# Stacked chunk halves, an earlier root, later sample taps, interleaved output panels and five stores, in a gated four-branch layer on eight cores

## The chip, the cores and the metric

The kernel runs on the 8 cores of one Trainium2 chip, as one program on each. The metric is the time of one execution on the device, in microseconds (us), of the slowest core. Each core has TensorE (PE, matmuls into PSUM), VectorE (DVE), ScalarE (ACT), GpSimd (POOL) and SyncE (SP, which issues the DMAs here); each works through its own queue in order and waits on semaphores.

## The reference, cut to what matters

```python
h = rmsnorm(x, g_pre)
(a_u, a_v, a_z, b_a, b_b, b_z, c_x, c_z, d_b, d_c, d_x, d_z, gate_logits) = split(h @ w_in)
v_n   = layernorm(a_v, ln_v_g, ln_v_b)
out_a = gmlp_spatial(a_u, v_n, w_s, b_s) * silu(a_z)      # chunks of 128 tokens
glu   = b_a * sigmoid(b_b)
cb    = causal_depthwise(concat(conv_state, glu), conv_b_w) + conv_b_bias   # 31 taps
out_b = silu(layernorm(cb, ln_b_g, ln_b_b)) * silu(b_z)
out_c = multiscale_pool(concat(pool_state, c_x)) * silu(c_z)
out_d = d_b * causal_depthwise(concat(short_state, d_c * d_x), conv_d_w) * silu(d_z)
merged = sum over branches of sigmoid(gate) * (out_branch @ w_branch)
x = x + rmsnorm(merged @ w_out, g_post)
```

There are 2048 prompt tokens and 64 sample tokens of 1024 channels; a branch is 512 wide. Besides x the states of the three causal branches and v_n of the sample go out.

## The kernel before

Tokens are divided: a core owns 8 sample and 256 prompt tokens (W = 264), with a halo of 60 tokens ahead of them (NB = 324), and for the spatial mix all 64 sample tokens once more, the chunk (NH = 388). Channels lie on the partitions. All weights stream through seven slots in 104 panels of 128 x 1024, the units `UNITS` (L57 to L67): 8 opening panels BB/BA (the gated unit of the convolution), 4 panels V (the values of the spatial mix), CX/CZ, AU/AZ, then phases of gate panels G and branch panels BR with the panels DC/DX/DB/DZ between, BZ, and 8 output panels O. Phase 0 merges branch C, 1 A, 2 D, 3 B.

Every product is made of three single-pass ones. A factor is split into a rounded part `hi` (ScalarE copies it into fp32r) and a remainder `lo` (the difference, by VectorE for the weights, `low` at L601, and by VectorE or GpSimd for activations); TensorE adds hi*hi, hi*lo and lo*hi (`panel`, L1021). The loops over `UNITS` on the engines follow the same order: ScalarE rounds the weights of unit u + 5, VectorE writes the remainder of unit u + 4, and a matmul of unit u waits for both. Results go through six PSUM banks in a ring; a product that is six places on waits until the bank is free.

The opening panels multiply x with the first gain alone and are scaled afterwards (`scale_first`, L635), so that they need not wait for the norm. Among them TensorE computes the sums of squares (`all_squares`, L979, at the place `R_AT`), GpSimd the power, VectorE a diagonal matrix, and TensorE spreads the root over the partitions (`spread`, L989, at `RB_AT`). A place (u, k) is ahead of step k of 8 in panel u. Then VectorE writes `xs`, the scaled x, ScalarE `h_hi`, and VectorE and GpSimd in turn `h_lo` (L779 to L787, L417). `values` (L1033) multiplies with tokens as the stationary factor: tiles of 128, 128 and 64 tokens against 512 channels.

The 31 taps of the convolution are spread over the program by the list `CONV_STEPS` (L84): ScalarE multiplies (`tap_products`, L492), VectorE adds into two PSUM banks (`conv_tap`, L690). The 8 sample tokens have a path of their own, `conv_sample` (L701). Sum, centre, square and norm of the result follow at units that are counted from the last tap (`SUM_AT` to `LN_AT`). A branch result is rounded by `split_high` (L481) and its remainder made by `split_low` (L404), which the list `SPLITS` places one unit after the result; ScalarE does it after its own work of that unit.

At the end VectorE scales `yg` by the root of the output's norm and adds it to x, half of the groups itself and half through GpSimd (L945 to L956, L455), and SP stores four groups of two channel tiles.

## Time and profile before

| what | value |
|---|---|
| median of 3 runs | 360.88 us (360.77 to 361.32) |
| profiled execution, its time | 361.27 us |
| its span on the slowest core (core 4) | 359.3 us |
| spans of the eight cores | 355.4 to 359.3 us |
| busy, core 4: PE, DVE, ACT, POOL | 94%, 77%, 58%, 13% of the span |
| mean granted clock of TensorE, core 4 | 0.979 |

The span reaches from a core's first to its last instruction; the time has about 2 us more around it. Rows of a trace begin with the start in us from the span's start and the duration; "x3" stands for three instructions in one row, whose duration is then that of all three. In brackets stands how long the engine was idle before, and which instruction on which line released it. The engine is PE, DVE, ACT or POOL as named above; "DVEq" is VectorE's sequencer. A matmul of 264 columns is shown with some 0.28 us, while the next one starts 0.12 us later: they are pipelined, and their pitch is what counts.

### The profile page before, as it was taken

Reading aid. Unit: us, or ns where it says so; the run is one execution under the profiler, and the core shown is the slowest. Engines: PE = TensorE matmul, PEld = TensorE weight load, DVE = VectorE, ACT = ScalarE, POOL = GpSimd, SP = SyncE. Lnnn points to the kernel's source line nnn. Section 1 sums busy time; section 2 is a strip of 40 time slices with the busy share of each in tenths; the row PEclk is TensorE's granted clock in tenths of the full one; section 3 lists DMA queues with packets and bytes.
Section 4 is the critical chain, followed back from the end, with each engine's and each line's share of the span. In section 5 each row is a group of like instructions: output and inputs, shape, how many; then the busy total and the mean of one; then the engine's idle time right before and its main releaser. Section 6 shows DMA issues by size and latency. Waiting matters only on the chain.

```text
span 359.3 us, 6754 instructions; the slowest of 8 cores (355.4 to 359.3 us)
## 1 busy us (share of the span) xinstructions
PE 338.6 (94%) x2594; PEld 330.4 (92%) x2594; DVE 278.4 (77%) x412; ACT 209.4 (58%) x357; POOL 46.7 (13%) x56
## 2 busy tenths in 40 slices
PE   6999899999889999999999999999999999898970
PEld 6899787999889999999999999999999999898970
DVE  2746989999898787779989989889875657686435
ACT  3961476534544788886677688887454655454110
POOL 0001531032523000000000100000000002152002
PEclk9699999999999999999999999999999999999995
DMA  7998533455425465555555575555554555452003
GB/s 166 321 286 238 178 116 120 128 166 175 163 73 177 155 199 189 177 178 175 176 176 178 177 208 175 192 172 189 172 190 159 170 187 179 144 192 104 0 0 120
DMA packets 18191, 59.66 MB, mean 166 GB/s; under 512 B 1968, under 2 KB 3376, under 8 KB 18160
## 3 DMA queue, kind: packets, MB, share of 16 engines
q1 hardware_dynamic: 18160, 59.24, 51.3%
q8 instruction: 20, 0.33, 0.4%
q14 instruction: 11, 0.09, 0.1%
HBM read 57.83 MB, written 1.40 MB: 165 GB/s over the span
## 4 chain that ended last, share of the span: by engine, by line
PE 71%; DVE 13%; DVEq 6%; DMA 3%; issue 2%; POOL 2%; ACT 1%; ACTq 0%; SPq 0%
PE acc L1029 68%; DVE w_lo L605 4%; DMA xa<-in_x_t 2%; DVEq L670 1%; POOL mg_lo L412 1%; DVE xs L780 1%; DMA w_raw<-in_w_all 1%; DVEq L641 1%; DVEq L688 1%; DVE win L669 1%; PE pair L1054 1%; DVEq L699 1%; DVE xa L956 1%; DVE scaled L640 1%; DVE v_n L811 1%
## 5 line engine op out<-in xcount | busy, mean ns | idle before, releaser
L1029 PE MATMUL acc<-h_hi,w_hi 128*128 128x264 f32 (+2 forms) x544 | 155.8, 286 | 1.4 <-DVEq L688 1.4
L1029 PE MATMUL acc<-h_hi,w_lo 128*128 128x264 f32 (+2 forms) x544 | 155.2, 285 | 0.0
L1029 PE MATMUL acc<-h_lo,w_hi 128*128 128x264 f32 (+2 forms) x544 | 155.1, 285 | 0.0
L605 DVE TENSOR_TENSOR w_lo<-w_raw,w_hi 128x1024 fp32r<-128x1024 f32 x102 | 127.8, 1262 | 8.6 <-issue 0.8
L468 ACT ACTIVATE w_hi<-w_raw 128x1024 fp32r<-128x1024 f32 x102 | 107.2, 1055 | 30.7 <-DMA w_raw<-in_w_all 29.0
L1029 PEld LDWEIGHTS acc<-h_hi,w_hi 128*128 128x128 f32 x544 | 102.3, 188 | 1.8 <-DVE w_lo L605 1.6
L1029 PEld LDWEIGHTS acc<-h_lo,w_hi 128*128 128x128 f32 x544 | 102.4, 188 | 0.1
L1029 PEld LDWEIGHTS acc<-h_hi,w_lo 128*128 128x128 f32 x544 | 102.3, 188 | 0.0
L502 ACT ACTIVATE tap<-glu,col 128x256 f32<-128x256 f32 x120 | 50.9, 497 | 4.0 <-DVEq L833 1.6
L698 DVE TENSOR_TENSOR pair<-pair,tap 128x1024 f32<-128x1024 f32 x29 | 35.6, 1228 | 5.0 <-ACT tap L502 3.9
L1029 PE MATMUL acc<-out_hi,w_hi 128*128 128x264 f32 x128 | 36.4, 284 | 1.0 <-POOL out_lo L412 1.0
L1029 PE MATMUL acc<-out_hi,w_lo 128*128 128x264 f32 x128 | 36.3, 284 | 0.0
L1029 PE MATMUL acc<-out_lo,w_hi 128*128 128x264 f32 x128 | 36.2, 283 | 0.0
L412 POOL TENSOR_TENSOR out_lo<-res,out_hi 128x264 fp32r<-128x264 f32 x16 | 14.9, 934 | 126.2 <-ACT out_hi L490 126.2
L1029 PE MATMUL acc<-xg_hi,w_hi 128*128 128x324 f32 x64 | 21.9, 342 | 3.9 <-DVE w_lo L605 1.7
L1029 PEld LDWEIGHTS acc<-out_hi,w_hi 128*128 128x128 f32 x128 | 24.1, 188 | 1.2 <-POOL out_lo L412 1.2
L1029 PEld LDWEIGHTS acc<-out_lo,w_hi 128*128 128x128 f32 x128 | 24.1, 188 | 0.0
L1029 PEld LDWEIGHTS acc<-out_hi,w_lo 128*128 128x128 f32 x128 | 24.0, 188 | 0.0
L1029 PE MATMUL acc<-xg_hi,w_lo 128*128 128x324 f32 x64 | 20.7, 323 | 0.0
L1029 PE MATMUL acc<-xg_lo,w_hi 128*128 128x324 f32 x64 | 20.6, 321 | 0.0
L479 ACT ACTIVATE sig<-acc,col 128x264 f32<-128x264 f32 x24 | 11.4, 474 | 14.5 <-PE acc L1029 14.5
L1029 PE MATMUL acc<-mg_hi,w_hi 128*128 128x264 f32 x64 | 18.5, 289 | 1.2 <-POOL mg_lo L412 1.1
(146 smaller groups left out, 398.4 us busy)
## 6 DMA issues: line engine op xcount, KB each, us to landing
w_raw<-in_w_all SPq DMA_DIRECT2D x102, 512.0 KB, 3.6
out_y_t<-xa SPq DMA_DIRECT2D x4, 264.0 KB, 2.6
w_raw<-in_w_all SPq DMA_DIRECT2D x4, 256.0 KB, 8.0
xa<-in_x_t SPq DMA_DIRECT2D x3, 325.0 KB, 7.4
lnv<-in_lnv_rows SPq DMA_DIRECT2D x1, 512.0 KB, 9.3
col<-in_cols SPq DMA_DIRECT2D x1, 370.0 KB, 11.0
xa<-in_x_t SPq DMA_DIRECT2D x2, 162.5 KB, 4.3
bsx<-in_bs_rows SPq DMA_DIRECT2D x1, 272.0 KB, 7.4
```

Of the source, the lines that this page charges most:

```text
L412: pool.tensor_tensor(lo[:, c, :], src, f(hi)[:, c, :], ALU.subtract).then_inc(res_lo_done, 1)
L468: act.activation(w_hi[s][:, :], w_raw[s][:, :], ACT.Copy).then_inc(w_hi_done, 1)
L479: return act.activation(sig[:, SIG[key] % SIGS, 0:n], src, ACT.Sigmoid, bias=bias)
L502: ins = act.activation(tap[:, t % 2, c, :], glu[:, c, at:at + PT], ACT.Copy, scale=c1("conv_w", c * CK + t))
L605: dve.tensor_tensor(w_lo[s][:, :], w_raw[s][:, :], f(w_hi[s]), ALU.subtract).then_inc(w_lo_done, 1)
L640: dve.tensor_tensor(scaled[:, u % SCALED, :], bank(UNITS[u], NB), x_sum[:, 0:NB], ALU.mult).then_inc(scaled_ready, 1)
L641: dve.drain().then_inc(free(UNITS[u]), 1)
L669: dve.tensor_tensor(dst[:, 2 * d - 1:CL], src[:, 2 * d - 1:CL], src[:, d - 1:CL - d], ALU.add)
L670: dve.drain()
L688: dve.drain().then_inc(free(job), 1)
L698: dve.tensor_tensor(dst, conv_ps, tap[:, t % 2, :, :], ALU.add).then_inc(tap_used, 1)
L1029: ins = pe.matmul(bank(key, n), wt[s][:, wk], part[:, k, c0:c0 + n], start=(k == 0 and m == 0), stop=(k == nk - 1 and m == 2))
```

## The change

Five edits, and what follows from them:

- The chunk leaves `h_hi` and `h_lo` (388 columns become 324) and has a tile of its own, `h_chunk`, with the rounded 64 tokens beside their remainders, 128 columns. In `values` one matmul with `w_hi` then makes both hi*hi (partitions 0 to 63) and lo*hi (64 to 127), and one with `w_lo` adds hi*lo. ScalarE copies the lower half out (`v_low`), and VectorE adds it. In the last values panel the chunk comes first.
- `R_AT`, `RB_AT`: the squares' product stands ahead of step 6 of panel 2 instead of step 2 of panel 3, the spreading ahead of step 4 of panel 3 instead of step 1 of panel 4. VectorE's remainders of weight panels 5, 6 and 7 move behind the chunk's scaling and into the loop over `h_lo`.
- Each values panel has one tap instead of 1, 2 and 1; one gate panel more has one; `conv_sample` moves to gate panel 4 of phase 1. What is counted from the last tap moves by one unit.
- The first two output panels are interleaved: steps 0 to 5 of O0, 0 to 5 of O1, then 6 and 7 of each. After AZ, DZ and BZ ScalarE rounds the branch result ahead of its own work of the next unit (`AT_ONCE`).
- The tail has five parts of 2, 2, 1, 2 and 1 channel tiles; GpSimd adds three, VectorE two, whose scaled values lie in PSUM.

VectorE's queue between the root and the first gated product, before (`w_lo` is a weight remainder, one for each panel; the first row is that of panel 4, the second last that of panel 7):

```order
L605 TENSOR_TENSOR w_lo_65<-w_raw_58,w_hi_72 128x1024
L618 TENSOR_SCALAR r_in<-pair 97x4
L631 TENSOR_TENSOR diag<-col,r_col 97x388
L605 TENSOR_TENSOR w_lo_66<-w_raw_59,w_hi_73 128x1024
L771 COPY x_sum<-pair 128x324
...
L776 TENSOR_TENSOR xs<-xs,pair 128x8x64
L605 TENSOR_TENSOR w_lo_67<-w_raw_60,w_hi_74 128x1024
L780 SCALAR_TENSOR_TENSOR xs<-xa,pair 128x324 x3
L784 TENSOR_TENSOR h_lo<-xs,h_hi 128x388
...
L787 TENSOR_TENSOR h_lo<-xs,h_hi 128x388
L640 TENSOR_TENSOR scaled<-acc,x_sum 128x324
L605 TENSOR_TENSOR w_lo_61<-w_raw_54,w_hi_68 128x1024
L605 TENSOR_TENSOR w_lo_62<-w_raw_55,w_hi_69 128x1024
```

and after, from the diagonal on:

```order
L651 TENSOR_TENSOR diag<-col,r_col 97x388
L790 COPY x_sum<-pair 128x324
...
L795 TENSOR_TENSOR xs<-xs,pair 128x8x64
L625 TENSOR_TENSOR w_lo_67<-w_raw_60,w_hi_74 128x1024
L800 SCALAR_TENSOR_TENSOR xs<-xa,pair 128x324 x3
L806 TENSOR_TENSOR h_lo<-xs,h_hi 128x324
L800 SCALAR_TENSOR_TENSOR xs<-xa,pair 128x324
L625 TENSOR_TENSOR w_lo_68<-w_raw_61,w_hi_75 128x1024
...
L625 TENSOR_TENSOR w_lo_62<-w_raw_55,w_hi_69 128x1024
L809 TENSOR_TENSOR h_lo<-xs,h_hi 128x324
L810 TENSOR_TENSOR h_chunk<-xs,h_chunk 128x8x64
L660 TENSOR_TENSOR scaled<-acc,x_sum 128x324
```

The remainder that stood between the diagonal and the broadcast's first use now stands behind the chunk's scaling, two stand inside the loop, and the chunk's remainder is new.

VectorE's queue in the values panels, before:

```order
L693 TENSOR_SCALAR pair<-glu,col 128x256 x4
L605 TENSOR_TENSOR w_lo_67<-w_raw_60,w_hi_74 128x1024
L698 TENSOR_TENSOR pair<-pair,tap 128x1024
L706 TENSOR_TENSOR tap_prod<-glu,col 128x992
L708 TENSOR_REDUCE cb<-tap_prod 128x4x8
L710 TENSOR_TENSOR cb<-cb,col 128x4x8
L698 TENSOR_TENSOR pair<-pair,tap 128x1024
L605 TENSOR_TENSOR w_lo_61<-w_raw_54,w_hi_68 128x1024
L698 TENSOR_TENSOR pair<-pair,tap 128x1024
L605 TENSOR_TENSOR w_lo_62<-w_raw_55,w_hi_69 128x1024
L800 MEMSET v_in 128x3
```

and after:

```order
L713 TENSOR_SCALAR pair<-glu,col 128x256 x4
L625 TENSOR_TENSOR w_lo_68<-w_raw_61,w_hi_75 128x1024
L718 TENSOR_TENSOR pair<-pair,tap 128x1024
L625 TENSOR_TENSOR w_lo_62<-w_raw_55,w_hi_69 128x1024
L718 TENSOR_TENSOR pair<-pair,tap 128x1024
L625 TENSOR_TENSOR w_lo_63<-w_raw_56,w_hi_70 128x1024
L824 TENSOR_TENSOR acc<-acc,v_low 64x512
L828 MEMSET v_in 128x3
```

The three instructions of the sample taps and one tap are gone from here, and the sum of the chunk's halves is new.

The diff, cut to its core:

```diff
-R_AT, RB_AT = (3, 2), (4, 1)
+R_AT, RB_AT = (2, 6), (3, 4)
...
 PRODUCT_AT = {AT["CX", 0, 2] + 2 * c + 1: c for c in range(CT)}
-CONV_STEPS = [u for u, (n, ph, i) in enumerate(UNITS) if n in ("DC", "DB") or (n == "G" and (ph < 2 or (ph, i) < (2, 3)))]
-CONV_STEPS = [AT["V", 0, r] for r in (0, 1, 1, 2)] + CONV_STEPS
+CONV_STEPS = [u for u, (n, ph, i) in enumerate(UNITS) if n in ("DC", "DB") or (n == "G" and (ph < 2 or (ph, i) < (2, 4)))]
+CONV_STEPS = [AT["V", 0, r] for r in range(3)] + CONV_STEPS
+SAMPLE_AT = AT["G", 1, 4]
...
+AT_ONCE = ("AZ", "DZ", "BZ")
...
+Y_PARTS = [(0, 2), (2, 4), (4, 5), (5, 7), (7, 8)]
+Y_POOL = 3
+Y_STORES = (0, 1, 3, 2, 4)
...
-    h_hi = sb("h_hi", [P, KT, NH], F32R)
+    h_hi = sb("h_hi", [P, KT, NB], F32R)
-    h_lo = sb("h_lo", [P, KT, NH], F32R)
+    h_lo = sb("h_lo", [P, KT, NB], F32R)
+    h_chunk = sb("h_chunk", [P, KT, 2 * DEC], F32R)
...
-        for g in (0, 2, 1, 3):
-            sp.wait_ge(y_ready[g], 1)
-            sp.dma_start(y_t[:, 2 * g:2 * g + 2, :], x[:, 2 * g:2 * g + 2, OWN:NB]).then_inc(stored, 16)
-        sp.wait_ge(stored, 16 * (KT // 2))
+        for n in Y_STORES:
+            m = slice(*Y_PARTS[n])
+            sp.wait_ge(y_ready[n], 1)
+            sp.dma_start(y_t[:, m, :], x[:, m, OWN:NB]).then_inc(stored, 16)
+        sp.wait_ge(stored, 16 * len(Y_PARTS))
...
-        for g in range(KT // 4):
-            pool.wait_ge(y_scaled, g + 1)
-            m = slice(2 * g, 2 * g + 2)
-            pool.tensor_tensor(x[:, m, OWN:NB], x[:, m, OWN:NB], yg[:, m, :], ALU.add).then_inc(y_ready[g], 1)
+        for n in range(Y_POOL):
+            pool.wait_ge(y_scaled, n + 1)
+            m = slice(*Y_PARTS[n])
+            pool.tensor_tensor(x[:, m, OWN:NB], x[:, m, OWN:NB], yg[:, m, :], ALU.add).then_inc(y_ready[n], 1)
...
         act.wait_ge(cols_loaded, 16)
+        act.wait_ge(xs_chunk_ready, 1)
+        act.activation(h_chunk[:, :, 0:DEC], xs[:, :, NB:NH], ACT.Copy).then_inc(chunk_hi_done, 1)
             act.wait_ge(xs_ready, k + 1)
-            act.activation(h_hi[:, k, :], xs[:, k, :], ACT.Copy).then_inc(h_hi_done, 1)
+            act.activation(h_hi[:, k, :], xs[:, k, 0:NB], ACT.Copy).then_inc(h_hi_done, 1)
                 high(u + HI_AHEAD)
+            if u and UNITS[u - 1][0] in AT_ONCE:
+                for item in SPLITS[u - 1]:
+                    split_high(item)
+            if (name, i) == ("V", KT // 2 - 1):
+                act.wait_ge(v_low_done, 1)
+                act.activation(v_low[:, :], bank(("V", 0, CHUNKS), WB)[DEC:2 * DEC, :], ACT.Copy).then_inc(v_low_ready, 1)
...
                                    scale=c1("ln_g", c)).then_inc(ln_sig_ready, 1)
-            for item in SPLITS.get(u - 1, ()) if u - 1 != AT["BR", 3, KT // 2 - 1] else ():
+            for item in SPLITS.get(u - 1, ()) if UNITS[u - 1][0] not in AT_ONCE and u - 1 != AT["BR", 3, KT // 2 - 1] else ():
...
                     conv_tap(t)
-                    if t == 1:
-                        conv_sample()
+            if u == SAMPLE_AT:
+                conv_sample()
...
         diagonals("R", NH)
-        low(5)
...
         dve.tensor_tensor(xs[:, :, chunk], xs[:, :, chunk], r_bc[:, chunk].unsqueeze(1).to_broadcast([P, KT, DEC]), ALU.mult)
-        low(6)
-        dve.drain()
+        dve.drain().then_inc(xs_chunk_ready, 1)
+        low(5)
+        LOWS = {3: 6, 7: 7}
                                      ALU.mult).then_inc(xs_ready, 1)
+            if k in LOWS:
+                low(LOWS[k])
                 dve.wait_ge(h_hi_done, k - 1)
-                dve.tensor_tensor(h_lo[:, k - 2, :], xs[:, k - 2, :], f(h_hi)[:, k - 2, :],
+                dve.tensor_tensor(h_lo[:, k - 2, :], xs[:, k - 2, own], f(h_hi)[:, k - 2, :],
         dve.wait_ge(h_hi_done, KT - 1)
-        dve.tensor_tensor(h_lo[:, KT - 2, :], xs[:, KT - 2, :], f(h_hi)[:, KT - 2, :], ALU.subtract).then_inc(h_lo_dve, 1)
+        dve.tensor_tensor(h_lo[:, KT - 2, :], xs[:, KT - 2, own], f(h_hi)[:, KT - 2, :], ALU.subtract).then_inc(h_lo_dve, 1)
+        dve.tensor_tensor(h_chunk[:, :, DEC:2 * DEC], xs[:, :, chunk], f(h_chunk)[:, :, 0:DEC],
+                          ALU.subtract).then_inc(chunk_lo_done, 1)
...
+                chunk_v = bank(("V", 0, CHUNKS), WB)[0:DEC, :]
+                dve.wait_ge(v_low_ready, 1)
+                dve.tensor_tensor(chunk_v, chunk_v, v_low[:, :], ALU.add)
+                dve.drain()
...
             if u == 1:
-                low(READY - 2)
...
         dve.wait_ge(side_done, SIDE["YB"] + 1)
-        for g in range(KT // 2):
-            m = slice(2 * g, 2 * g + 2)
-            dve.tensor_tensor(yg[:, m, :], yg[:, m, :], bank("YB").unsqueeze(1).to_broadcast([P, 2, W]),
-                              ALU.mult).then_inc(y_scaled, 1)
-            if g >= KT // 4:
-                dve.drain()
-                dve.tensor_tensor(x[:, m, OWN:NB], x[:, m, OWN:NB], yg[:, m, :], ALU.add).then_inc(y_ready[g], 1)
+        for n, part_ in enumerate(Y_PARTS):
+            m, k = slice(*part_), part_[1] - part_[0]
+            spread_bank = bank("YB").unsqueeze(1).to_broadcast([P, k, W])
+            if n < Y_POOL:
+                dve.tensor_tensor(yg[:, m, :], yg[:, m, :], spread_bank, ALU.mult).then_inc(y_scaled, 1)
+            else:
+                scaled_y = pair[:, :, 0:W] if k == 2 else bank("SPARE").unsqueeze(1)
+                dve.tensor_tensor(scaled_y, yg[:, m, :], spread_bank, ALU.mult)
+                dve.drain()
+                dve.tensor_tensor(x[:, m, OWN:NB], x[:, m, OWN:NB], scaled_y, ALU.add).then_inc(y_ready[n], 1)
...
-        def panel(key, s, k0, nk, hi, lo, c0, n, ready=None):
-            bank_free(key)
-            for k in range(nk):
+        def panel(key, s, k0, nk, hi, lo, c0, n, ready=None, ks=None):
+            ks = ks or range(nk)
+            if 0 in ks:
+                bank_free(key)
+            for k in ks:
                                     stop=(k == nk - 1 and m == 2))
-            ins.then_inc(acc_done, 1)
+            if nk - 1 in ks:
+                ins.then_inc(acc_done, 1)
-            tiles = [slice(OWN + ST + t * P, OWN + ST + (t + 1) * P) for t in range(CHUNKS)] + [slice(NB, NH)]
-            for t, cols_ in enumerate(tiles):
+            last = r == KT // 2 - 1
+            def tile(t):
                 key = ("V", 0, t)
+                cols_ = slice(OWN + ST + t * P, OWN + ST + (t + 1) * P)
                     bank_free(key)
-                n = cols_.stop - cols_.start
                 for kk in range(2):
-                    if t == 0:
-                        h_ready(2 * r + kk)
+                    h_ready(2 * r + kk)
                     for m, (part, wt) in enumerate([(h_hi, w_hi), (h_hi, w_lo), (h_lo, w_hi)]):
-                        ins = pe.matmul(bank(key, WB)[0:n, :], part[:, 2 * r + kk, cols_], wt[s][:, wk],
-                                        start=(r == 0 and kk == 0 and m == 0),
-                                        stop=(r == KT // 2 - 1 and kk == 1 and m == 2))
+                        ins = pe.matmul(bank(key, WB), part[:, 2 * r + kk, cols_], wt[s][:, wk],
+                                        start=(r == 0 and kk == 0 and m == 0), stop=(last and kk == 1 and m == 2))
+                return ins
+            def chunk():
+                key = ("V", 0, CHUNKS)
+                if r == 0:
+                    bank_free(key)
+                    pe.wait_ge(chunk_lo_done, 1)
+                for kk in range(2):
+                    k, wk = 2 * r + kk, slice(kk * WB, (kk + 1) * WB)
+                    def lows():
+                        pe.matmul(bank(key, WB)[0:DEC, :], h_chunk[:, k, 0:DEC], w_lo[s][:, wk], start=False, stop=False)
+                    if k:
+                        lows()
+                    ins = pe.matmul(bank(key, WB), h_chunk[:, k, :], w_hi[s][:, wk], start=(k == 0), stop=(k == KT - 1))
+                    if not k:
+                        lows()
+                return ins
+            if not last:
+                tile(0)
+                tile(1)
+                ins = chunk()
+            else:
+                chunk().then_inc(v_low_done, 1)
+                tile(0)
+                ins = tile(1)
...
+        LATE = 6
...
-            if u >= HALVED:
+            if u >= HALVED and u != AT["O", 0, 1]:
...
-                panel((name, ph, i), s, 0, KT, mg_hi, mg_lo, 0, W, before)
+                if i == 0:
+                    panel((name, ph, 0), s, 0, KT, mg_hi, mg_lo, 0, W, before, range(0, LATE))
+                    pe.wait_ge(w_lo_done, u - HALVED + 2)
+                    for ks in (range(0, LATE), range(LATE, KT)):
+                        if ks.start:
+                            panel((name, ph, 0), s, 0, KT, mg_hi, mg_lo, 0, W, before, ks)
+                        panel((name, ph, 1), (u + 1) % SLOTS, 0, KT, mg_hi, mg_lo, 0, W, None, ks)
+                elif i > 1:
+                    panel((name, ph, i), s, 0, KT, mg_hi, mg_lo, 0, W, before)
                     keep_clock(FILL.get((u, k), 0))

```

## Rows read from the trace of the kernel before

**Rows 1.** Waits of TensorE: who for whom, us in total, times, longest.

```profile
PE acc L1029 <- DVE w_lo L605: 1.7, 1, 1.7
...
PE acc L1010 <- DVE t_left L854: 1.4, 1, 1.4
```

**Rows 2.** Chain that ended last, in order of time (start us, us, what).

```profile
31.25 0.50 DVE x_sum L771
...
102.88 0.39 PE acc L1010 x2
...
306.07 0.48 ACT gate L570
...
308.08 7.95 PE acc L1029 x63
...
325.79 20.75 PE acc L1029 x168
```

**Rows 3.** Timeline of TensorE, opening panels and first values panel.

```profile
24.06 0.32 PE L1029 MATMUL acc<-xg_hi,w_hi 128*128 128x324 f32 x1
...
25.86 1.45 PE L985 MATMUL pair<-ones_dm,x_sq 128*97 128x1 f32 x16
...
30.40 0.81 PE L994 MATMUL pair<-diag,ones 97*128 97x388 f32 x2
...
49.69 0.39 PE L1046 MATMUL acc<-w_hi,h_hi 128*64 128x512 f32 x1
...
51.09 0.40 PE L1046 MATMUL acc<-w_hi,h_hi 128*128 128x512 f32 x1
```

**Rows 4.** Timeline of VectorE, from the root to the values panels.

```profile
27.43 0.16 DVE L618 TENSOR_SCALAR r_in<-pair 97x4 f32<-97x4 f32 x1 [4.75 <-PE pair L985]
...
29.24 1.22 DVE L605 TENSOR_TENSOR w_lo<-w_raw,w_hi 128x1024 fp32r<-128x1024 f32 x1
...
33.23 0.69 DVE L776 TENSOR_TENSOR xs<-xs,pair 128x512 f32<-128x512 f32 x1
...
36.55 0.56 DVE L784 TENSOR_TENSOR h_lo<-xs,h_hi 128x388 fp32r<-128x388 f32 x1
...
40.28 0.93 DVE L787 TENSOR_TENSOR h_lo<-xs,h_hi 128x388 fp32r<-128x388 f32 x1
...
41.75 2.54 DVE L605 TENSOR_TENSOR w_lo<-w_raw,w_hi 128x1024 fp32r<-128x1024 f32 x2
...
51.90 1.70 DVE L605 TENSOR_TENSOR w_lo<-w_raw,w_hi 128x1024 fp32r<-128x1024 f32 x1
...
61.43 1.19 DVE L706 TENSOR_TENSOR tap_prod<-glu,col 128x992 f32<-128x992 f32 x1
...
64.22 1.23 DVE L698 TENSOR_TENSOR pair<-pair,tap 128x1024 f32<-128x1024 f32 x1
```

**Rows 5.** Timeline of GpSimd, its last remainder of h.

```profile
41.00 1.07 POOL L420 TENSOR_TENSOR h_lo<-xs,h_hi 128x388 fp32r<-128x388 f32 x1 [0.22 <-ACT h_hi L535]
```

**Rows 6.** Timeline of the tail, VectorE and GpSimd.

```profile
351.11 1.93 DVE L952 TENSOR_TENSOR yg<-yg,acc 128x528 f32<-128x528 f32 x3 [0.95 <-PE acc L994]
...
351.89 2.38 POOL L458 TENSOR_TENSOR xa<-xa,yg 128x528 f32<-128x528 f32 x2 [2.20 <-DVE yg L952]
...
353.14 1.70 DVE L956 TENSOR_TENSOR xa<-xa,yg 128x528 f32<-128x528 f32 x1
...
355.54 0.71 DVE L956 TENSOR_TENSOR xa<-xa,yg 128x528 f32<-128x528 f32 x1
```

**Rows 7.** Timeline of TensorE, the last matmuls ahead of two stops.

```profile
306.84 0.28 PE L1029 MATMUL acc<-out_hi,w_lo 128*128 128x264 f32 x1
...
324.45 0.28 PE L1029 MATMUL acc<-mg_hi,w_lo 128*128 128x264 f32 x1
```

**Rows 8.** Timeline of VectorE, the tap ahead of gate panel 5 of phase 1.

```profile
225.29 1.23 DVE L698 TENSOR_TENSOR pair<-pair,tap 128x1024 f32<-128x1024 f32 x1 [0.42 <-ACT tap L502]
```

**Rows 9.** The page's row of the granted clock, 40 equal slices, tenths of full speed.

```profile
PEclk9699999999999999999999999999999999999995
```

More of the change, by code:

```diff
@@ L130 @@
 take_side("YB")
+take("SPARE")
 SIG = {x: n for n, x in enumerate(x for x in UNITS if x[0] in ("BB", "CZ", "AZ", "DZ", "BZ") or (x[0] == "G" and x[1] < 3))}
@@ L295, in build @@
     ln_ready, ln_sig_ready = sem("ln_ready"), sem("ln_sig_ready")
-    y_squared, y_sq_used, y_scaled, y_ready = sem("y_squared"), sem("y_sq_used"), sem("y_scaled"), [sem(f"y_ready{g}") for g in range(KT // 2)]
+    y_squared, y_sq_used, y_scaled = sem("y_squared"), sem("y_sq_used"), sem("y_scaled")
+    y_ready = [sem(f"y_ready{n}") for n in range(len(Y_PARTS))]
     stored, states_ready, states_stored = sem("stored"), sem("states_ready"), sem("states_stored")
```

5 lines of the change are left out of this document (4 added, 1 removed).

## Prediction

> **What bounds the kernel now.** The waits of TensorE come first: none is above 1.7 us, and two that matter lie before 103 us, one on a weight remainder that VectorE writes (1.7 us) and one on a bank that VectorE still reads (1.4 us) [rows 1]. The chain of waits says why: from the root's broadcast at 31.25 us it runs along VectorE, nearly without a break, to the bank that lets TensorE go at 102.88 us [rows 2]. So up to 103 us VectorE sets the pace and TensorE, however little it has to do, ends up waiting for it. From there the chain is TensorE's own matmuls up to the last merge phase, with two stops: at 308.08 us and at 325.79 us [rows 2]. The end is VectorE's scaling, its adds and the stores. The reader should therefore cost each edit on the engine that the chain is on at that place, not on TensorE everywhere.
>
> **The root, sooner.** The product of squares moves ahead of 12 matmuls: it started at 25.86 us, the matmul at its new place at 24.06 us, 1.80 us sooner [rows 3]. VectorE was waiting for it, idle for 4.75 us [rows 4], so all of this is taken up. The broadcast product followed 4.54 us later, in PE's queue; now 18 instead of 21 matmuls lie between, 3 x 0.15 less, so it runs at 24.06 + 4.09 = 28.15 us instead of 30.40 [rows 3]. Its diagonal was done just ahead of 29.24 us [rows 4], 3.4 us after the squares began, and would now be done at about 27.5: it doesn't decide. VectorE goes on 2.25 us sooner, at 29.0 instead of 31.25 us.
>
> Against that, the remainder of panel 5 (1.22 us) ran at 29.24 us in the shadow of the broadcast, and now runs behind the chunk's scaling, on the chain [rows 4]. TensorE wants panel 5 at about 34.2 us (28.15, the broadcast's product, the last 4 of panel 3's 8 steps and panel 4, at 0.45 us a step); it is done near 32.9. The chunk's remainder is a new VectorE instruction of 512 elements, priced like the scaling of the same 512, 0.69 us. In return the four remainders of h lose 64 of 388 columns, 0.08 us each of 0.47 that they hold the queue, and the last of them no longer stands waiting for ScalarE, 0.93 instead of 0.56 us [rows 4]. Together 2.25 - 1.22 - 0.69 + 0.31 + 0.37 = **1.0 us** sooner at the first gated product. That the remainder of panel 7 is made before the chunk's, at about 40 to 40.6 us, takes TensorE's 1.7 us wait at that panel away [rows 1]; it wants it at 41.3.
>
> **The values.** A tile of 64 chunk tokens took six matmuls in 1.40 us, 0.233 each, as much as a full one [rows 3]: stacking makes it four, so 8 x 0.233 = 1.9 us less on TensorE. Alone that is worth nothing at 103 us, since VectorE's queue decides there. VectorE loses the sample taps, 64.22 - 61.43 = 2.79 us, and one tap of 1.23 us with its drain of 0.1 [rows 4], and gains the sum of the two halves, 0.69 us with 0.1 of drain. Net 2.79 + 1.33 - 0.79 = **3.3 us**. The new copy of the low half sits on ScalarE, between TensorE's finish near 57 us and VectorE's arrival near 64, and costs nothing; if VectorE were early, it would cost about 0.6.
>
> So VectorE reaches 103 us 1.0 + 3.3 = 4.3 us sooner. TensorE, by what it no longer does or waits for, could be 1.7 + 1.9 + 1.4 = 5.0 us sooner: it still waits, and 4.3 decides.
>
> **A price that the trace only brackets: VectorE against GpSimd.** Two weight remainders of 1024 elements now stand inside the loop in which GpSimd writes its four remainders of h. Such an instruction took 1.70 instead of 1.23 us beside GpSimd once, and two that began during a GpSimd remainder of 1.07 us took 2.54 us together, so nothing extra [rows 4, 5]. Bounds: 0, and about 1.7 us (each of two weight remainders and a remainder of h held for half of a 1.07 us instruction or a little more). I take 0.6: the mean of the two outcomes, 0.47 and 0, for each of the two, and 0.1 for the remainders of h. The Trainium skill ("SBUF — State Buffer", section "Who interferes with whom") says that a VectorE instruction with two SBUF inputs and a GpSimd instruction that reads SBUF exclude each other for the whole instruction; that speaks for the upper end and against putting the weight remainders there. The trace agrees at the tail, where a VectorE add beside GpSimd's lasted 1.70 instead of 0.71 us [rows 6], and not at 41.75 us. This leaves 4.3 - 0.6 = **3.7 us**.
>
> **Merge phase and output panels.** At 306.84 us TensorE had issued three of four steps of the first merge panel and went on at 308.08 [rows 2, 7]: 1.24 us less a pitch of 0.12 is 1.1 us lost. ScalarE rounded the last branch tile only after its gate of 306.07 us, which waits for TensorE [rows 2]. With the rounding ahead of the gate the tile is ready near 306.1, before TensorE wants it at 307: **1.1 us** gained. At the output panels TensorE issued at 324.45 us and next at 325.79 [rows 2, 7], 1.2 us lost on the last merged tile. Now 18 matmuls of panel 1 stand ahead of that step, 18 x 20.75/168 = 2.2 us [rows 2], so it is covered with some 0.9 us to spare: **1.2 us**. The second panel's weights are waited for 2.2 us sooner than its place, and its remainder is written four units ahead.
>
> **The debt moved to phase 1.** The 2.79 us of sample taps and, from then on, every tap one step later come behind a tap that had 0.42 us of idle time ahead of it, once per three panels [rows 8]. VectorE falls 2.4 us behind and needs over 40 us to recover. TensorE notices only when a bank of a branch panel is wanted again: six banks on, one group of three panels (72 matmuls of 0.12, 8.9 us) less one panel, some 5.9 us. Cost 0 while that holds. The layer norm's products move with its sums by one panel each, so their distance stays.
>
> **The tail.** Before: three double multiplies in 1.93 us from 351.11, an add of 1.70 us held up by GpSimd's two adds (2.38 us), a multiply and an add to 355.54 + 0.71 = 356.25 us [rows 6]. After: three double and one single multiply ahead of the first add (2.3 us), 0.1, 0.71, then a single multiply and add (0.35 + 0.1 + 0.4): 355.1. The adds read PSUM and no longer meet GpSimd, whose three adds end at 351.89 + 2.38 + 0.6 = 354.9. That is 1.2 us sooner; but six of the eight rows are then stored within a microsecond, so the transfers may take part of it. Bounds 0 to 1.2; I take **0.8**.
>
> **The sum.** 3.7 + 1.1 + 1.2 + 0.8 = 6.8 us. The profiled execution took 361.27 us, 0.39 above the median of the runs, 360.88: 354.5 by its own time, **354.1 us** against the median.
>
> **The rivals.**
> 1. VectorE and GpSimd hold each other up fully in the loop, as at 51.90 and 353.14 us [rows 4, 6]: 1.7 instead of 0.6, 1.1 us later, 355.2. Chance 0.17; the row of 41.75 us speaks against it [rows 4]. This is what the rule of the Trainium skill's page on SBUF, cited above, would give.
> 2. No hindrance there, and the tail gains all its 1.2 us: 354.1 - 0.6 - 0.4 = 353.1. Chance 0.13.
> 3. The tail or the output panels give nothing, because stores or the last remainder end as late as before: 0.8 to 1.2 later, up to 355.3. Chance 0.07.
> 4. The change doesn't do what it says in phase 1: the sample taps come back as a bank wait of TensorE. At most 2.4 us, 356.5. Chance 0.04. Against it stands the 5.9 us reserve.
> 5. Slower. The granted clock was 0.6 of full speed in the second slice of the span, behind the first waits for data, and 9 tenths or more in every slice from there to the last but one [rows 9]. If a new wait, say for the diagonal or for the banks of the values, dropped TensorE to its lower level, 1.2 instead of 2.4 GHz, each microsecond at it would cost half; beyond 2 x 6.8 = 13.6 us there the kernel is slower, and all of the values' 64 matmuls (14.9 us, doubled) would give 354.1 + 14.9 = 369. Chance 0.04. Against: the wait of 1.7 us at panel 7 and that of 1.4 us near 103 us left the clock at 9 [rows 1, 9].
>
> **How the numbers follow.** The forecast has 0.55. Its own bounds (hindrance 0 to 1.7, tail 0 to 1.2) give 353.1 to 356.0; rivals 1 to 3 lie within. 0.2 us more above takes in part of rival 4. Below, VectorE's lead may be worth up to 0.7 more, which TensorE could use (5.0 less 4.3), and the two waits that I count without the refill of the pipeline a little: the range is 352.2 to 356.2, and rival 5, half of rival 4 and the tails of the rest lie outside. A measurement of this kernel tells 0.2% (0.7 us) from no change. All cases but 5 are faster by more: 0.95; rival 5 splits by how long the clock stays low: same 0.02, slower 0.03.
>
> **What would show it.** Right: the squares' product within a microsecond of 24 us on that core, no wait of TensorE at panel 7, 16 matmuls of 512 per values panel, TensorE released from its last early wait near 99 us (102.88 less 3.7), still by VectorE; no waits on the last branch tile and on the last merged tile; last VectorE add about 1 us nearer to the broadcast of the tail. Wrong: a wait of TensorE for a weight remainder at panels 5 to 8, one between 103 and 306 us, a clock below full after 20 us, or an early release by something other than VectorE, in which case the 4.3 us was not the term that counted.

## The result, and the profile after

The changed kernel took 354.9 us (median of 9 runs, 353.91 to 356.3) beside 360.21 us of the kernel before (10 runs on the same chips). The ratio is 0.9852, 95% interval 0.9833 to 0.9871: 5.3 us less, 4.6 to 6.0. Forecast were 6.8 us less. The sign and the range held; three terms of the sum were mis-sized. That the time came within 0.8 us of the forecast 354.1 is partly luck: the kernel before was 0.7 us faster in these runs than in those that the forecast started from, and the gain was short by 1.5 us.

The cores start at different times (the squares' product stood between 20.5 and 22.9 us on the eight cores, 22.1 to 25.9 before), because TensorE ran at its lower level for some us on some cores behind the first waits for data (between 8 and 16 us the granted clock was 0.68 and then 0.50 on core 4 of the kernel before, 0.85 and 0.73 on core 6 of the changed one). So here everything is counted from the squares' product, and its own time, for which the prediction wanted about 24 us, tells little: it was 21.07 us on core 4. It now stands 1.80 us of matmuls sooner, so a distance that is 0.61 shorter means 2.4 us gained. "VectorE's second gated product" is `scaled` of panel 1, the one behind the remainders of h, which the prediction calls the first. All are medians of the eight cores' timelines:

| from the squares' product to ... | before | after | forecast for after |
|---|---|---|---|
| the broadcast product | 4.54 | 4.16 | 4.09 |
| VectorE's second gated product | 15.27 | 18.53 | 17.9 |
| the statistics of the values | 43.29 | 42.30 | 41.4 |
| the bank of the second mix freed | 77.02 | 76.41 | 75.1 |
| from there to the tail's first scaling | 248.29 | 245.57 | 246.0 |
| from there to VectorE's last add | 5.14 | 3.92 | 4.0 |
| from there to the end of the span | 3.06 | 3.74 | 3.4 |

So up to the second mix 2.4 us were gained and not 3.7, in the phases 2.7 and not 2.3, at the tail 0.5 and not 0.8.

TensorE's waits after, as [rows 1] of before: what it waits for, total, times, longest.

```profile
PE acc L1061 <- DVEq L661: 1.7, 1, 1.7
PE acc L1040 <- DVE t_left L881: 1.4, 1, 1.4
...
PE acc L1061 <- POOL out_lo L424: 1.1, 1, 1.1
PE acc L1061 <- DVEq L708: 1.0, 1, 1.0
```

The 1.7 us on panel 7's remainder have become 1.7 us on panel 7's bank, which VectorE frees with its second gated product (L661); VectorE still lets TensorE go ahead of the second mix (L881). The wait for the last merged tile is gone on all cores. The one for the last branch tile is left on 2 of 8, this core among them.

The chain of waits after, as [rows 2]: start, us, what.

```profile
29.51 1.23 DVE w_lo L625
...
32.99 1.37 DVE w_lo L625
...
37.25 1.37 DVEq L661
38.62 1.09 DVE h_lo L809
39.71 0.60 DVE h_chunk L810
40.72 0.54 issue
41.26 1.23 DVE w_lo L625
...
93.93 2.53 DVEq L708
...
295.50 4.81 DMA w_raw<-in_w_all
300.33 1.06 ACT w_hi L480
301.78 1.71 POOL out_lo L424
303.54 36.75 PE acc L1061 x300
```

It runs as forecast along VectorE up to the second mix, and now three weight remainders lie on it between 29 and 39 us. (The third is the row at 37.25 us, which the chain puts under VectorE's sequencer, L661; the timeline below shows the remainder there. The row at 93.93 us lies over two more.) The second half shows what the forecast overlooked at the merge phase: the rounding of the branch tile stands behind a weight panel whose transfer landed at 300.3 us.

VectorE's timeline in the loop over h (start, us, line, operation, idle time before it), beside [rows 4].

```profile
32.91 1.45 DVE L625 TENSOR_TENSOR w_lo<-w_raw,w_hi 128x1024 fp32r<-128x1024 f32 x1
...
37.17 1.45 DVE L625 TENSOR_TENSOR w_lo<-w_raw,w_hi 128x1024 fp32r<-128x1024 f32 x1
38.55 1.17 DVE L809 TENSOR_TENSOR h_lo<-xs,h_hi 128x324 fp32r<-128x324 f32 x1
...
41.26 1.23 DVE L625 TENSOR_TENSOR w_lo<-w_raw,w_hi 128x1024 fp32r<-128x1024 f32 x1 [0.54 <-issue]
...
90.06 0.45 DVE L689 TENSOR_TENSOR win<-win 128x279 f32<-128x279 f32 x1 [0.43 <-issue]
```

GpSimd's timeline of the same stretch, beside [rows 5].

```profile
32.25 1.03 POOL L432 TENSOR_TENSOR h_lo<-xs,h_hi 128x324 fp32r<-128x324 f32 x1 [7.13 <-ACT h_hi L549]
33.58 1.52 POOL L432 TENSOR_TENSOR h_lo<-xs,h_hi 128x324 fp32r<-128x324 f32 x1 [0.30 <-ACT h_hi L549]
36.51 1.03 POOL L432 TENSOR_TENSOR h_lo<-xs,h_hi 128x324 fp32r<-128x324 f32 x1 [1.41 <-ACT h_hi L549]
37.84 1.52 POOL L432 TENSOR_TENSOR h_lo<-xs,h_hi 128x324 fp32r<-128x324 f32 x1 [0.30 <-ACT h_hi L549]
```

Read side by side: a weight remainder that starts while GpSimd is at work takes 1.45 instead of 1.23 us, GpSimd's next one, started in turn under it, 1.52 instead of 1.03, and VectorE's remainder of h behind that 1.17 instead of about 0.5. The distance from the broadcast's first use (x_sum) to the second gated product was 9.88 us before and is 13.51 now on all eight cores; two weight remainders more and the chunk's make 2.45 with the savings that the prediction counts, so about 1.2 us of holding up are left (1.0 to 1.1 if counted against e1 below, whose loop is 10.10 us long without these two).

VectorE's and GpSimd's timeline of the tail after, beside [rows 6].

```profile
344.77 1.66 DVE L981 TENSOR_TENSOR yg<-yg,acc 128x528 f32<-128x528 f32 x3 [0.87 <-PE acc L1024]
...
347.13 0.70 DVE L986 TENSOR_TENSOR xa<-xa,pair 128x528 f32<-128x528 f32 x1
...
348.26 0.43 DVE L986 TENSOR_TENSOR xa<-xa,acc 128x264 f32<-128x264 f32 x1
...
345.55 3.08 POOL L470 TENSOR_TENSOR xa<-xa,yg 128x528 f32<-128x528 f32 x3 [2.11 <-DVE yg L981]
```

VectorE's add beside GpSimd's now takes 0.70 us, as it reads its second value from PSUM, where it took 1.70 before; in e7 below, whose scaled values lie in SBUF again, it took 1.71. This part is as forecast.

### The profile page after: what moved, and what is told of

Read it like the earlier page. It is cut to its first block, busy times and chain, and to the rows that moved or that the text cites. A ratio compares the mean times of both kernels' runs of the same rounds, so it can differ in the third digit from the quotient of the medians.

```text
span 352.3 us, 6747 instructions; the slowest of 8 cores (350.4 to 352.3 us)
## 1 busy us (share of the span) xinstructions
PE 332.6 (94%) x2586; PEld 326.1 (93%) x2586; DVE 276.3 (78%) x415; ACT 209.4 (59%) x359; POOL 48.3 (14%) x57
## 4 chain that ended last, share of the span: by engine, by line
PE 72%; DVE 13%; DVEq 6%; DMA 3%; issue 2%; POOL 1%; ACT 1%; ACTq 0%; SPq 0%
PE acc L1061 69%; DVE w_lo L625 4%; DMA xa<-in_x_t 2%; DVEq L690 1%; DMA w_raw<-in_w_all 1%; DVEq L661 1%; DVE xs L800 1%; DVEq L708 1%; DVE win L689 1%; DVEq L719 1%; DVE scaled L660 1%; DVE v_n L839 1%; PE pair L1115 1%; PE acc L1042 1%; POOL out_lo L424 0%
## 5 line engine op out<-in xcount | busy, mean ns | idle before, releaser
L424 POOL TENSOR_TENSOR out_lo<-res,out_hi 128x264 fp32r<-128x264 f32 x16 | 15.7, 984 | 122.0 <-ACT out_hi L502 122.0
L1061 PE MATMUL acc<-xg_hi,w_hi 128*128 128x324 f32 x64 | 21.0, 328 | 4.8 <-DVE w_lo L631 2.5
L1061 PE MATMUL acc<-xg_hi,w_lo 128*128 128x324 f32 x64 | 19.9, 311 | 0.0
L410 POOL TENSOR_TENSOR r_col<-r_in,nhalf 88x3 f32<-88x3 f32 (+1 forms) x3 | 2.7, 905 | 113.7 <-DVEq L645 92.3
```

The source lines that it names most:

```text
L424: pool.tensor_tensor(lo[:, c, :], src, f(hi)[:, c, :], ALU.subtract).then_inc(res_lo_done, 1)
L1061: ins = pe.matmul(bank(key, n), wt[s][:, wk], part[:, k, c0:c0 + n], start=(k == 0 and m == 0), stop=(k == nk - 1 and m == 2))
```

## The experiments

Each is the changed kernel with the edit shown, unless said otherwise. "Product", "statistics" and "bank" are the distances of rows 2 to 4 of the table above, "phases" the fifth, "tail" the sum of the last two.

| kernel | ratio to before (95%) | product | statistics | bank | phases | tail |
|---|---|---|---|---|---|---|
| after | 0.9852 (0.9833 to 0.9871) | 18.53 | 42.30 | 76.41 | 245.57 | 7.66 |
| e1 remainders back | 0.977 (0.9739 to 0.9801) | 15.11 | 39.69 | 73.79 | 245.76 | 7.59 |
| e2 h by VectorE | 0.9848 (0.9814 to 0.9882) | 18.69 | 42.06 | 76.19 | 245.59 | 8.35 |
| e3 unstacked | 0.9787 (0.9765 to 0.9809) | 18.49 | 41.49 | 75.60 | 245.81 | 7.72 |
| e4 sample taps back | 0.9908 (0.9873 to 0.9943) | 18.53 | 45.09 | 78.81 | 245.79 | 7.56 |
| e5 rounding first | 0.9822 (0.9795 to 0.9849) | 18.48 | 42.25 | 76.36 | 245.82 | 7.70 |
| e6 = e1 + e3 | 0.9757 (0.9731 to 0.9783) | 15.05 | 38.84 | 72.93 | 246.43 | 7.57 |
| e7 tail in four | 0.9834 (0.9801 to 0.9866) | 18.52 | 42.28 | 76.37 | 245.50 | 8.12 |
| e8 = e1, root back | 0.9812 (0.9783 to 0.9841) | 15.49 | 40.03 | 74.14 | 245.66 | 7.54 |
| e9 = e1 + e5, root's sum first | 0.9741 (0.9705 to 0.9777) | 15.03 | 39.59 | 73.70 | 245.83 | 7.58 |
| e10 = e9, chunk by GpSimd | 0.970 (0.9663 to 0.9737) | 14.43 | 39.08 | 72.89 | 245.29 | 7.62 |
| e11 output panels plain | 0.9849 (0.9799 to 0.9899) | 18.49 | 42.26 | 76.34 | 247.45 | 7.62 |
| e12 = e10, store by ScalarE | 0.9756 (0.9734 to 0.9779) | 14.43 | 39.09 | 72.87 | 245.65 | 7.69 |

The distances repeat from core to core within about 0.15 us but for single cores; the ratios, each from other runs of the kernel before, are far coarser. Where they disagree, the distances are what is read.

**e1, the weight remainders back in their places.**

```diff
         diagonals("R", NH)
+        low(5)
...
-        low(5)
-        LOWS = {3: 6, 7: 7}
+        low(6)
...
-            if k in LOWS:
-                low(LOWS[k])
...
             if u == 1:
+                low(READY - 2)
                 low(READY - 1)
```

> Undoes one part of the change: the remainders of weight panels 5, 6 and 7 stand again behind the diagonal, behind the chunk's scaling and behind the second gated product. In the changed kernel the second gated product begins 18.5 us after the squares' product began, the statistics of the values 42.3 us after it, and the bank of the second mix is freed 76.4 us after it (median of eight cores). Theory 1, VectorE's queue is the chain up to that bank and GpSimd's remainders of h hold VectorE up in the loop by 1.4 us: panel 5's remainder goes back into the shadow of the broadcast (1.2 us), the 1.4 us of hindrance go, so the statistics stand at 39.9 us and the bank at 74.0 us, and the time is 2.4 us below that of the changed kernel (ratio to the kernel before about 0.978). Theory 2, TensorE needs these remainders that early: its waits at panels 5 to 7 come back, the values start as late as before, and the bank stays at 76.0 to 76.8 us, ratio 0.985.

Theory 1 held: statistics at 39.69, bank at 73.79, the ratio at 0.977. TensorE's wait at panel 7 went as well, as VectorE is now there in time. VectorE's timeline of this kernel shows panel 5's remainder in the shadow of the broadcast:

```profile
26.51 1.22 DVE L625 TENSOR_TENSOR w_lo<-w_raw,w_hi 128x1024 fp32r<-128x1024 f32 x1
28.05 0.50 DVE L791 COPY x_sum<-pair 128x324 f32<-128x324 f32 x1 [0.32 <-PE pair L1023]
```

VectorE still idles 0.32 us ahead of the broadcast, so there the remainder costs nothing. So that part of the change was a loss of 2.6 us. It has three parts, which this run takes back together: 1.1 us of panel 5's remainder in the shadow, about 1.0 us of holding up in the loop, and 0.54 us for which VectorE stood still behind the second gated product of the changed kernel (the row at 41.26 us above); this kernel doesn't have that stall, whose cause is not known (see the last section).

**e2, GpSimd out of the loop.** VectorE makes all eight remainders of h.

```diff
-        for k in range(1, KT, 2):
...
-            pool.tensor_tensor(h_lo[:, k, :], xs[:, k, 0:NB], f(h_hi)[:, k, :], ALU.subtract).then_inc(h_lo_pool, 1)
...
-            if k >= 2 and k % 2 == 0:
+            if k >= 2:
```

> GpSimd's four remainders of h go to VectorE, nothing else is moved, so GpSimd is idle in the loop. VectorE gets four more instructions of about 0.45 us. Theory 1, the 1.4 us by which the loop is longer than its instructions are VectorE and GpSimd excluding each other: they vanish, the weight remainders there fall from 1.45 to 1.23 us, and the second gated product begins 18.5 + 1.8 - 1.4 = 18.9 us after the squares' product. Theory 2, the slow rows have another cause (waiting for ScalarE's rounding): it begins at 18.5 + 1.8 = 20.3 us, the weight remainders stay at 1.45.

Product at 18.69: four instructions more, and nearly no time more. (Its tail's stores took 0.7 us longer on all cores, with the same code; why is not known.) VectorE's timeline of the loop:

```profile
33.76 1.22 DVE L621 TENSOR_TENSOR w_lo<-w_raw,w_hi 128x1024 fp32r<-128x1024 f32 x1
34.90 0.49 DVE L802 TENSOR_TENSOR h_lo<-xs,h_hi 128x324 fp32r<-128x324 f32 x1
...
38.37 1.23 DVE L621 TENSOR_TENSOR w_lo<-w_raw,w_hi 128x1024 fp32r<-128x1024 f32 x1
```

With GpSimd idle, the same instructions at the same places take 1.22 and 1.23 us. The two engines hold each other up, and the help of GpSimd was worth nothing there. The Trainium skill ("SBUF — State Buffer", section "Who interferes with whom") has a VectorE instruction with two SBUF inputs and a GpSimd instruction that reads SBUF exclude each other for the whole instruction. The rows of the changed kernel agree with that within some 0.3 us: GpSimd's remainder of 33.58 us, begun under VectorE's that ended at 34.36, ended at 35.10, where 1.03 us more would be 35.39.

**e3, the stacking undone.**

```diff
-                        pe.matmul(bank(key, WB)[0:DEC, :], h_chunk[:, k, 0:DEC], w_lo[s][:, wk], start=False, stop=False)
...
+                    for m, (at, wt) in enumerate([(0, w_hi), (0, w_lo), (DEC, w_hi)]):
+                        ins = pe.matmul(bank(key, WB)[0:DEC, :], h_chunk[:, k, at:at + DEC], wt[s][:, wk],
...
-                dve.tensor_tensor(chunk_v, chunk_v, v_low[:, :], ALU.add)
```

> Undoes the stacking alone: the chunk's 64 tokens take three matmuls of 64 columns per step again, as before, and ScalarE's copy of the lower half and VectorE's sum of the halves go. TensorE gets 8 matmuls more, 1.9 us. Theory 1, VectorE's queue sets the pace there: the statistics of the values begin 0.8 us sooner (41.5 instead of 42.3 us after the squares' product), the bank of the second mix is freed at 75.6 instead of 76.4 us, and the time falls by up to 0.8 us although TensorE does more. Theory 2, TensorE's values panels end last: the statistics begin up to 1.1 us later and the time rises by as much.

Statistics at 41.49, bank at 75.60: both 0.8 sooner, theory 1. With 1.9 us more matmuls TensorE now has no wait left between the values and the second mix; that at panel 7's bank stays. The edit that saved TensorE 8 matmuls cost the kernel 0.8 us on VectorE's queue.

**e4, the sample taps back.**

```diff
-SAMPLE_AT = AT["G", 1, 4]
+SAMPLE_AT = AT["V", 0, 1]
```

> The sample taps alone go back from phase 1 to the second values panel. Theory 1, VectorE's queue sets the bank of the second mix: it is freed 2.8 us later, 79.2 us after the squares' product, and the time rises by 2.8 us (ratio to the kernel before about 0.993); from there to the tail's scaling nothing changes, since the debt was free there. Theory 2, TensorE or ScalarE set the pace and the taps were hidden: under 1 us later, ratio 0.985 to 0.987.

The bank is 2.40 us later, not 2.79: here VectorE's stall of 0.43 us at 90 us is missing (see the last section). The phases didn't change, so the debt in phase 1 was free, as forecast.

**e5, the rounding ahead of the weight panel.**

```diff
-            if READY <= u + HI_AHEAD < NU:
-                high(u + HI_AHEAD)
             if u and UNITS[u - 1][0] in AT_ONCE:
...
+            if READY <= u + HI_AHEAD < NU:
+                high(u + HI_AHEAD)
```

> At the three places where a branch result is rounded at once, ScalarE rounds it ahead of the weight panel that is five places on, instead of behind it. In the changed kernel TensorE still waited for the last branch tile's remainder on 2 of 8 cores (1.1 and 0.9 us), and on 8 of 40 in the profiles of five kernels with this order. Theory 1, the rounding stands behind a weight panel whose DMA lands late on some cores: the wait is gone on all 8 cores, the fastest stretch from the second mix to the tail's scaling stays at 245.3 us, and the time falls by 0 to 0.5 us, as the slowest core need not be one of these. Theory 2, GpSimd's own remainder (0.75 to 1.7 us) is what is late: the wait stays on 1 to 3 cores.

No core waits for the branch tile any more, also in e9, e10 and e12, which keep this order: 0 of 32 cores, where 15 of the 72 cores with the changed kernel's order waited 0.6 to 1.1 us. Theory 1. In the time it can't be told apart: the intervals of the two ratios overlap.

**e6, e1 without the stacking.**

> Undoes the stacking in the kernel whose weight remainders stand back in their places (first experiment). There TensorE waited for VectorE 1.6 us in two waits ahead of the second mix, with the bank freed 73.8 us after the squares' product. Theory 1, two engines are now close: VectorE would be done 0.8 us sooner (73.0), TensorE with 1.9 us more is there at 73.8 - 1.6 + 1.9 = 74.1 us, so TensorE takes over, has no wait left there, and the kernel is 0 to 0.4 us slower than with the stacking; what was a loss in the changed kernel is a gain here. Theory 2, VectorE's queue decides as before: 0.8 us faster, the bank freed at 73.0 us.

VectorE is 0.85 us sooner (38.84), TensorE has no wait left ahead of the second mix, and the phases take the gain back (246.43, since TensorE arrives there later). Bank and phases together are 319.36 us, 319.55 in e1. The 0.8 us of theory 2 aren't there; whether stacking is a small gain or a small loss here is too close to tell. TensorE has taken over, so an edit that cost 0.8 us costs about nothing once VectorE's queue is shorter.

**e7, the tail in four parts.**

```diff
-Y_PARTS = [(0, 2), (2, 4), (4, 5), (5, 7), (7, 8)]
-Y_POOL = 3
+Y_PARTS = [(0, 2), (2, 4), (4, 6), (6, 8)]
+Y_POOL = 2
...
-                scaled_y = pair[:, :, 0:W] if k == 2 else bank("SPARE").unsqueeze(1)
+                scaled_y = yg[:, m, :]
```

> The tail alone goes back to four parts, two of them added by GpSimd, VectorE's scaled values in SBUF. In the changed kernel the stretch from the first scaling to VectorE's last add took 3.92 us (5.14 before) and from there to the end of the span 3.74 us (3.06 before). Theory 1, the change cut 1.2 us of instructions and the crowded stores gave 0.7 us of it back: both stretches go back to 5.1 and 3.1 us, and the time rises by 0.5 us. Theory 2, the longer end has nothing to do with the stores: it stays at 3.7 us, and the time rises by 1.2 us.

5.12 and 3.00 us: both ends went back, theory 1. The five parts were worth 0.5 us.

**e8, the root alone.** e1 with the places of before.

```diff
-R_AT, RB_AT = (2, 6), (3, 4)
+R_AT, RB_AT = (3, 2), (4, 1)
```

> In the kernel of the first experiment (weight remainders in their old places) the squares' product and the broadcast go back to their old places too, 12 and 15 matmuls later. Theory 1, the earlier root alone is worth its 2.2 us on VectorE's queue when nothing is put on that queue for it: seen from the squares' product the bank of the second mix is freed at 74.2 instead of 73.8 us, and the product itself stands 1.8 us later, so the kernel is 2.2 us slower than that of the first experiment (ratio to the kernel before about 0.983). Theory 2, the root was not on the chain: no more than 0.5 us slower.

Bank at 74.14, and the product 1.80 later: 2.15 us, theory 1. So the earlier root gained 2.15 us, and the weight remainders that were moved for it lost 2.6, the stall included. TensorE's wait for panel 7's remainder is back in this kernel (1.8 us) and absent in e1: the earlier root alone had taken it away.

**e9, the losses mended.** e1 and e5, and the following.

```diff
-        low(4)
         dve.wait_ge(cols_loaded, 16)
         square_mean("R", NH)
+        low(4)
         diagonals("R", NH)
```

> The kernel of the first experiment (remainders of panels 5 to 7 in their old places), with the rounding of branch tiles ahead of the weight panel as in the fifth, and with the remainder of panel 4 behind the sum that starts the root instead of ahead of it (in 4 of 40 core profiles of the kernels with the early root a late panel 4 put the broadcast 5.3 to 5.7 instead of 4.1 us behind the squares' product). Theory 1, these are the remaining losses of the change: the broadcast stands 4.1 us behind the squares' product on all 8 cores, the bank of the second mix at 73.8 us, no wait of TensorE for a branch tile's remainder, and the time is 0 to 0.6 us below the first experiment's (ratio to the kernel before 0.975 to 0.977). Theory 2, the late panel 4 holds the root back wherever it stands, as the diagonal is queued behind it: the broadcast is late on some cores still.

The broadcast stands at 4.07 to 4.16 us on all eight cores, as theory 1 has it. In the changed kernel one core had 5.25: there VectorE waited 2.25 us for the rounding of a late panel 4, with the root's sum queued behind it. The two theories weren't put to the test, though: on none of the 24 cores of e9, e10 and e12 did that remainder wait more than 0.12 us at its new place, so what a panel later than that would do is not shown.

**e10, the chunk's remainder by GpSimd.** e9 and the following.

```diff
-        dve.tensor_tensor(h_chunk[:, :, DEC:2 * DEC], xs[:, :, chunk], f(h_chunk)[:, :, 0:DEC],
-                          ALU.subtract).then_inc(chunk_lo_done, 1)
...
         power("R", NH)
+        pool.wait_ge(chunk_hi_done, 1)
+        pool.tensor_tensor(h_chunk[:, :, DEC:2 * DEC], xs[:, :, NB:NH], f(h_chunk)[:, :, 0:DEC],
```

> As the kernel beside it, and the chunk's remainder (0.6 us on VectorE's queue) is made by GpSimd, ahead of its remainders of h. Theory 1, VectorE's queue still sets the bank of the second mix by 1.6 us ahead of TensorE: freed 0.6 us sooner (73.2), and the time falls by 0.6 us. Theory 2, GpSimd's longer list meets VectorE's remainders of h in the loop and holds them up as in the changed kernel: less than 0.2 us gained, or up to 0.5 lost.

Bank at 72.89, 0.81 sooner, of which 0.51 stand at the statistics already and are the chunk's remainder; the other 0.30 come behind them, where VectorE's stall in the pooling windows (0.45 us in e9) is missing in this kernel. So theory 1 with 0.5 us, and the rest is not owed to the edit as such. TensorE's wait there fell only from 1.4 and 0.3 to 1.1 us. On the same chip as e9 the ratio was 0.970, median 351.14 us: faster than the kernel before and the changed one.

**e11, the output panels one after another.** The first two are made as the others.

```diff
-            if u >= HALVED and u != AT["O", 0, 1]:
+            if u >= HALVED:
...
-                if i == 0:
-                    panel((name, ph, 0), s, 0, KT, mg_hi, mg_lo, 0, W, before, range(0, LATE))
...
+                panel((name, ph, i), s, 0, KT, mg_hi, mg_lo, 0, W, before)
```

> The changed kernel with the output panels one after another again. Theory 1, the interleaving alone covers the remainder of the last merged tile: TensorE's wait for it (1.0 to 1.3 us before) is back on all 8 cores, the stretch from the second mix to the tail's scaling is 1.2 us longer (246.5 us on the cores without other waits), the time rises by 1.2 us. Theory 2, that tile is ready sooner now for other reasons (what is rounded at once, the earlier release): the wait is under 0.4 us and the time the same.

TensorE's waits of this kernel, the row that was gone:

```profile
PE acc L1061 <- POOL mg_lo L424: 1.1, 1, 1.1
```

It is back on all eight cores (1.0 to 1.1), and the phases take 247.45 instead of 245.57 us, 1.6 more on the best cores (246.92 to 245.29). These 1.6 us are four matmuls that began 0.32, 0.23, 1.33 and 0.23 us behind the one before them instead of 0.12: a small stop one step ahead of the last tile, the stop for the last tile, and a slow start behind each. Theory 1, though the time's interval is too wide to show it.

**e12, the last store by ScalarE.** e10 and the following.

```diff
-        for n in Y_STORES:
+        for n in Y_STORES[:-1]:
...
+        act.wait_ge(y_ready[-1], 1)
+        act.dma_start(y_t[:, m, :], x[:, m, OWN:NB]).then_inc(stored, 16)
```

> The fastest kernel so far (with the chunk's remainder on GpSimd), and the last of the five stores is issued by ScalarE, which is idle then, instead of as the fifth in SyncE's queue. In the changed kernel the last add ended at 348.69 us, but its store was issued at 349.44, behind two others (0.4 to 0.5 us each). Theory 1, the 0.6 to 0.7 us by which the end behind the last add grew are that queue: the stretch from the last add to the end of the span falls from 3.7 to 3.1 us and the time by 0.5 to 0.7 us (ratio to the kernel before about 0.968). Theory 2, the transfers themselves share the DMA engines: it stays at 3.6 to 3.8 us and the time is the same.

Theory 1 fell. ScalarE issued at once, but the stretch behind the last add stayed at 3.77 us. Stretches of 1 us of this kernel on core 1, whose last add ended at 343.79 us (us, granted clock, share of the DMA engines, GB/s):

```profile
343.00:344.00 1.00, 0.50 0.63 223
344.00:345.00 1.00, 0.50 0.99 336
345.00:346.00 1.00, 0.50 0.97 335
346.00:347.00 1.00, 0.50 0.38 129
```

The DMA engines are full, at 335 GB/s, for 2 us behind the last add, whoever issues; the last transfer ends some 0.8 us before the span does, at 347.3 us. That is theory 2: behind the last add the end waits for bytes. The ratio, from another chip than e10's, shows no gain either.

## Why the prediction was right or wrong

**VectorE up to the second mix** bounded, as forecast, and the chain shows it again; e3, e4 and e10 confirm it by taking work off that queue or putting it on. The term of 3.7 us measured 2.4. What was mis-sized, from the distances: the root's step was 2.16 instead of 2.25; the hindrance between VectorE and GpSimd was 1.2 instead of 0.6 us, near rival 1, whose mechanism e2 showed; and VectorE stood for 0.54 and 0.43 us at two instructions without any wait that the profile shows, which the sum didn't have at all. These come to 1.7 us, and the term was short by 1.3; the 0.4 us the other way lie in small terms and were not traced. The mean of "0 or half an instruction" was the wrong guess, and the row of 41.75 us that spoke for 0 was misread: the first of its two remainders began 0.3 us before GpSimd's instruction ended (41.00 + 1.07), so it could not lose more than that, and the two took 2.54 us where e1 has 2.42 for two. In the loop each engine's next instruction is ready under the other's, so every one meets.

**The step that failed** is that TensorE's wait at panel 7 would go. The remainder came in time (done at 38.62 us on core 3, wanted near 39.2), but the bank behind it is freed by VectorE's second gated product, and that had become late. The prediction has this product 1.0 us sooner; by its own terms that is true only of what comes behind the remainder of panel 7, which now stands ahead of it. Less 1.23 us for that, and with 0.6 us of hindrance, it is 0.8 us later; it measured 18.53 - 1.80 - 15.27 = 1.5 us later. The wait changed its name, at 1.7 us. It cost no time by itself, as TensorE still waits for VectorE further on. The move did: the prediction priced it as 1.22 us lost from a shadow and one wait won. Beside e1, where the remainders stand in their old places and the wait at panel 7 is gone, the changed kernel lost 2.6 us and kept the wait.

**The values.** That fewer matmuls are worth nothing there was right. The sizes were right too: the sum costs 0.8 us (e3), and the sample taps give back 2.79 us at the statistics, 2.4 at the bank (e4). But the conclusion that follows was not drawn: stacking by itself was a loss of 0.8 us in this kernel.

**Merge phase and output panels** gave 2.7 instead of 2.3 us. The second wait went, and e11 put it at 1.6 on the best cores, more than the 1.2 counted, which left out the slow starts and the small stop ahead of it. The first went only on 6 of 8 cores: the prediction saw the gate that TensorE releases, not the weight panel that now stands ahead of the rounding (e5).

**The tail** gained 0.5 instead of 0.8, within its bounds; the transfers took the part that was feared, as e12 shows.

**Rival 4** (the debt) did not happen: between the second mix and 300 us TensorE has no wait above 0.25 us on any core. **Rival 5**, a drop to the lower level, did not on most cores, but see below. What remains between the medians of the cores (5.7 us by the table) and the time (5.3 us, 4.6 to 6.0) is within the interval.

## What to carry to other kernels

A move is priced on the queue that it lands in: what the moved instruction was hidden behind at its old place, what it meets at the new one, and which later instruction of the same queue another engine waits for. Saving work on an engine that waits gains nothing, and if the saving costs the engine that is waited for a single instruction, it is a loss until the bound has moved. Two instructions of VectorE and GpSimd that read two values each from SBUF are to be counted as one after the other where each starts under the other, as in the loop over h here (1.45 and 1.17 us on VectorE for 1.23 and 0.49, 1.52 on GpSimd for 1.03).

## Not expected of the hardware

**Stalls that belong to a place in the instruction stream.** VectorE stood for 0.54 us behind the second gated product and for 0.43 us in the pooling windows, on all eight cores, without a releaser. In e1, e5, e7, e8, e9, e11 and the changed kernel the second stands ahead of the same `win` instruction of 279 columns; with VectorE instructions added earlier (e2) it comes some instructions sooner, ahead of a `win` of 291 columns; with some taken out (e3, e6) later, at `res`; in e4, e10 and e12 it is missing. The first is missing in e2 and wherever the weight remainders stand in their old places (e1, e6, e8, e9, e10, e12). The kernel before had none between 24 and 103 us on core 4, and one of 0.51 us at 212 us. Behind each of these stalls, 0.7 to 3.4 us after its end, the trace has a transfer of 8 KB on the queue that it calls instruction (on core 0 of the changed kernel at 42.6 and 91.1 us, behind stalls that ended at 41.0 and 89.8 us). But it has such transfers at 40.8 and 89.3 us on core 0 of the kernel before too, where VectorE did not stall. So the stalls stand where the program is being loaded; that the loading causes them is not shown, as no run varied it.

**The clock at a wait.** On core 5 the granted clock fell behind the two waits of 1.0 and 1.4 us ahead of the second mix. Stretches of 4 us (TensorE busy, matmuls, granted clock, DMA share, GB/s):

```profile
91.00:95.00 4.00, 2.99 (x25) 1.00 0.39 131
95.00:99.00 4.00, 2.56 (x17) 0.85 0.42 135
99.00:103.00 4.00, 4.00 (x26) 0.72 0.00 0
103.00:107.00 4.00, 4.00 (x33) 1.00 0.51 147
```

TensorE fell from 2.4 to 1.2 GHz for part of these stretches, and this core's phases took 247.06 us, 1.5 more than the median. It was the same on one or two cores of e4, e5, e7, e9 and e11 (granted 0.57 to 0.69 in the 4 us behind the second wait), and on none of the other kernels; the two waits of the kernel before were 1.4 us each. Since the slowest core is the metric, it can cost a run all of it; what decides which core it hits stays open.
